# A decoder step on eight cores: the first token groups' sums and roots in a new order, four early taps moved to VectorE, and a smaller GpSimd share in the norms

## The chip, the cores and the metric

One Trainium2 chip, eight cores, one launch. Every core runs the same program; the time is that of the slowest core, in device microseconds (us). Engines: TensorE (PE) multiplies, VectorE (DVE), ScalarE (ACT) and GpSimd (POOL) do elementwise work, SyncE (SP) issues the transfers.

## The reference

Two layers, for a prompt of 1024 tokens and 8 short samples of 4 tokens each, D = 1024. Layer 0: root-mean-square norm, a projection to five parts of 512 channels, a gated convolution of 31 taps with a layernorm and SiLU beside a gated convolution of 3 taps, an output projection, then a SwiGLU feed-forward net of 2816. Layer 1: latent attention and a feed-forward net. The part that the change touches most:

```python
u = rmsnorm(x, g) @ w_in
a_val, a_gate, b_gate, c_gate, b_in = jnp.split(u, ...)
glu = a_val * sigmoid(a_gate)
a = silu(layernorm(causal_dwconv(apad, wa) + ba, lng, lnb))
z = c_gate * b_in
b = b_gate * causal_dwconv(zpad, wb)
out = concatenate([a, b]) @ w_out
```

## The kernel before

Each core computes layer 0 for the whole prompt and one sample (1028 tokens), and layer 1 for its own 128 prompt tokens and its sample. Tokens lie on the free axis in three groups g = 0, 1, 2 of 344, 344 and 340; channels lie on 128 partitions in eight chunks. A product in near-float32 is three matmuls per chunk: high by high, high by low, low by high. So ScalarE makes the high part of each weight block (`Stream.high`) and of the operand (`high_x`), GpSimd or VectorE makes the low part (`Stream.low`, `low_x`), and one block times one group is 24 matmuls on TensorE.

`front_stage` is the first stage: 20 weight blocks in the order CONV_SEQ (gate and value of the first part for i = 0 to 3, then the blocks of the second). The order on each engine is written out by hand; engines wait for each other by semaphores alone. Blocks 0 and 1 run group by group (`first_product(n, g)`), since the tokens are still landing. The norm's root is not needed for the products: it is multiplied in afterwards. For each group ScalarE squares the tokens (`square_x`, two halves), VectorE folds the squares (`fold_x`), TensorE sums them over partitions with a matrix of ones (`sum_x`, L542), ScalarE takes the root (`root_x`, L663), and VectorE inverts it (`invert_x`, L882). The squares of one group stand where those of the next will, so `square_x(g)` waits for `sum_x(g - 1)`. `scale_gate(0)` then multiplies gate block 0 with the inverse root (L860), ScalarE takes the sigmoid (L605), and TensorE's block 2 waits for the first of these, as it overwrites that bank.

After that, VectorE runs the 31 taps of channel chunk i (`convolve(i)`, L801 and L810), each 1024 tokens wide, once GpSimd has written the gated values (L740, L741). Some taps of chunks 1 to 3 are "early": ScalarE multiplies (`early_tap`, L639 and L646) and GpSimd adds (L768), queued between blocks. EARLY_TAPS gives their number for each chunk; three are queued behind each block from EARLY_FROM on. GATES_AT says in front of which tap VectorE scales the next gate. Ahead of block LN_SUMS (16) TensorE waits for the last chunk's sum (L560 waits for L920), for the layernorm.

`Norm` holds the shared steps of later norms. Its `shares` cuts the eight chunks in two: GpSimd takes the first POOL_SHARE of them, VectorE the rest, both for the residual add (kind "post", L239) and for the low part (kind "pre", L251). `high` on ScalarE is cut at the same place, so that GpSimd can start on its part. Of the kind "late" with a gain, VectorE does both parts (L246). `out_stage` uses the same constant for the low part of group 2.

Of the kernel before, what the change touches and what calls it, by code (L numbers as in the profile page):

```python
# [11 lines left out]
ALU = mybir.AluOpType  # L12
ACT = mybir.ActivationFunctionType
# [12 lines left out]
GROUPS = 3  # L26
# [51 lines left out]
class Norm:  # L78
# [4 lines left out]

    POOL_SHARE = 3

    def __init__(self, nc, ctx, c, tag, units, space=None, total=None, ready=None, folds=0):
        self.c, self.units, self.folds = c, units, folds
# [258 lines left out]
RAW = 3  # L348
# [26 lines left out]
def front_stage(nc, c, t):  # L375
# [3 lines left out]
    with ExitStack() as ctx:  # L379
# [28 lines left out]
        table_warm = sb("table_warm", [P, 1])  # L408
# [39 lines left out]
        sample_taps = chunk_sum[:, 0:CC * DEC_SEQ * TAPS_A].rearrange("p (k s w) -> p k s w", k=CC, s=DEC_SEQ)  # L448

        PER_BLOCK = 3  # L450
        EARLY_TAPS, EARLY_FROM = (0, 6, 9, 12), (0, 3, 5, 8)
        early = {}
        for i in range(CC):
            for w in range(EARLY_TAPS[i]):
# [1 line left out]
        early_order = sum((early[n] for n in sorted(early)), [])  # L456
        early_scratch = [mix[:, CC + 1 + j, 0:SEQ] for j in range(2)]

        GATES_AT = {(0, 7): 1, (0, 24): 2, (1, 14): 3}
        LATE_GATES = (2, 3)  # L460

        def early_adds(i, w):
# [49 lines left out]
        @block.tensor  # L512
        def _(pe):
            def sum_squares(pe, g):
                pe.wait_ge(squared, g + 1)
                for k in range(CC):
                    mm = pe.matmul(sum_bank[g][:, 0:c.widths[g]], c.ones[:], squares[g % 2][:, k, 0:c.widths[g]], start=(k == 0), stop=(k == CC - 1))
                mm.then_inc(summed2, 1)

            def first_product(n, g):  # L520
                if (n, g) == (0, 0):
                    pe.wait_ge(w0_first_lo, 1)
                else:
                    stream.wait(pe, n)
                out, at = bank[n][g][:, 0:c.widths[g]], c.groups[g]
                for k in range(DC):
                    if n == 0 and k % PER_QUARTER == 0:
                        pe.wait_ge(operand_lo, QUARTERS * g + k // PER_QUARTER + 1)
                    if (n, g, k) == (0, 0, DC // 2):
                        stream.wait(pe, 0)  # L530
                    pe.matmul(out, c.w_hi[n][:, k, :], c.hi[:, k, at], start=(k == 0), stop=False)
                    pe.matmul(out, c.w_hi[n][:, k, :], c.lo[:, k, at], start=False, stop=False)
                    mm = pe.matmul(out, c.w_lo[n][:, k, :], c.hi[:, k, at], start=False, stop=(k == DC - 1))
                mm.then_inc(done, 1)

            def sum_x(g):
                pe.wait_ge(constants_set, 3)
                pe.wait_ge(x_folded, 2 * g + 2)
                if g >= 2:
                    pe.wait_ge(x_root_set, g - 1)  # L540
                for k in range(2):
                    mm = pe.matmul(x_total[g % 2][:, 0:c.widths[g]], c.ones[:], first_squares[0][:, k, 0:c.widths[g]], start=(k == 0), stop=(k == 1))  # L542
                mm.then_inc(x_summed, 1)

            for g in range(GROUPS):
                first_product(0, g)
                if g == 1:
                    sum_x(0)
                first_product(1, g)
                if g == 2:  # L550
                    sum_x(1)
                    sum_x(2)

            for n in range(FIRST_BLOCKS, CONV_BLOCKS):
                if n == LN_SUMS:
                    for g in range(GROUPS):
                        pe.wait_ge(chunk_added, CC - 1)
                        if g > 1:
                            pe.wait_ge(mean_set, g - 1)
                        pe.matmul(mean_bank[g][:, 0:c.widths[g]], c.ones[:], chunk_sum[:, c.groups[g]], start=True, stop=True).then_inc(summed, 1)  # L560
                stream.wait(pe, n)
                for g in range(GROUPS):
                    if n >= FIRST_BLOCKS:
                        pe.wait_ge(taken, GROUPS * (n - 2) + g + 1)
                    stream.product(pe, bank[n % 2][g][:, 0:c.widths[g]], n, c, g).then_inc(done, 1)
                    if n == LN_SUMS:
                        if g < 2:
                            pe.wait_ge(mean_set, GROUPS - 1 + g)
                        else:
                            pe.wait_ge(root_set, 1)  # L570
                        sum_squares(pe, g)

        @block.scalar
        def _(act):
# [73 lines left out]
            def high_x(g, j):  # L648
                act.wait_ge(x_landed[g][j * len(x_landed[g]) // QUARTERS], 16)
                for k in range(j * PER_QUARTER, (j + 1) * PER_QUARTER):  # L650
                    ins = act.activation(c.hi[:, k, c.groups[g]], c.y[:, k, c.groups[g]], ACT.Copy, scale=c.param[:, ROW_MIX_PRE + k:ROW_MIX_PRE + k + 1])
                ins.then_inc(operand_hi, 1)

            def square_x(g):
                if g:
                    act.wait_ge(x_summed, g)
                for j in range(2):
                    act.activation(first_squares[j][:, :, 0:c.widths[g]], c.y[:, j * CC:(j + 1) * CC, c.groups[g]], ACT.Square).then_inc(x_squared, 1)
# [4 lines left out]
                act.activation(x_rstd[:, c.groups[g]], x_total[g % 2][:, 0:c.widths[g]], ACT.Sqrt, bias=c.eps[:, 0:1], scale=1.0 / D).then_inc(x_root_set, 1)  # L663

            act.wait_ge(constants_set, 3)
            act.copy(table_warm[:], c.eps[:, 0:1])
            act.wait_ge(w0_first_landed, 16)
            act.copy(c.w_hi[0][:, 0:DC // 2, :], c.raw[0][:, 0:DC // 2, :]).then_inc(w0_first_hi, 1)
            act.wait_ge(param_landed, 16)
# [9 lines left out]
                high_x(1, j)  # L679
            square_x(1)  # L680
            root_x(0)
            stream.high(act, 2)
            for j in range(QUARTERS):
                high_x(2, j)
            square_x(2)
            root_x(1)
            root_x(2)
# [14 lines left out]
        def _(pool):  # L702
# [22 lines left out]
                pool.memset(c.eps[:, j:j + 1], eps).then_inc(constants_set, 1)  # L725
            pool.memset(c.ones[:], 1.0).then_inc(constants_set, 1)
            pool.memset(zpad[0][:, 0:PAD_B], 0.0).then_inc(pads_set, 1)
            pool.wait_ge(stream.lo_set, 1)
            for n in range(1, RAW):
                stream.low(pool, n)  # L730
            pool.wait_ge(x_rstd_set, GROUPS)
            pool.memset(apad[:, :, 0:PAD_A], 0.0).then_inc(pads_set, 1)
            for n, (s, i) in enumerate(CONV_SEQ):
                if s == A_GATE:
                    wait_taken(pool, (A_GATE, i))
                    pool.tensor_tensor(sig[i % 2], sig[i % 2], x_rstd, ALU.mult).then_inc(sig_scaled, 1)
                if s == A_VAL:
# [49 lines left out]
        def _(dve):  # L787
# [63 lines left out]
                    dve.wait_ge(sample_b, SAMPLE_B[i])  # L851
                dve.tensor_tensor(mix[:, CC + i, at], bank[n % 2][g][:, 0:c.widths[g]], mix[:, CC + i, at], ALU.mult).then_inc(b_done, 1)

            def scale_gate(i):
                n = place[A_GATE, i]
                if i >= 2:
                    dve.wait_ge(glu_done, 2 * (i - 1))
                for g in range(GROUPS):
                    dve.wait_ge(done, done_count(n, g))
                    dve.tensor_tensor(sig[i % 2][:, c.groups[g]], bank[n % 2][g][:, 0:c.widths[g]], x_rstd[:, c.groups[g]], ALU.mult).then_inc(gate_scaled, 1)  # L860

# [31 lines left out]
            low_first_weights(1, stream.hi_set, 1, stream.lo_set)  # L893
            low_x(0, 2)
            low_x(0, 3)
            fold_x(0)
            for j in range(QUARTERS):
                low_x(1, j)
            fold_x(1)
            invert_x(0)  # L900
            for j in range(QUARTERS):
                low_x(2, j)
            fold_x(2)
            invert_x(1)
            invert_x(2)
            dve.wait_ge(x_rstd_set, GROUPS)
            scale_gate(0)
            dve.wait_ge(pads_set, 2)
            convolve(0)
            convolve(1)  # L910
# [1604 lines left out]
```

## Time and profile before

| | us |
|---|---|
| median of 3 runs | 1555.13 |
| lowest and highest run | 1551.32, 1575.58 |
| the profiled execution's own time | 1562.08 |
| its span (core 6, the slowest) | 1560.2 |
| busy in that span: PE, DVE, ACT, POOL | 1453.5, 638.7, 381.5, 417.7 |

A span runs from a core's first to its last instruction. The profiled execution is 1.9 us longer than its span, and 6.95 us longer than the median.

### The profile page before, as it was taken

Reading aid. Unit: us, or ns where it says so; the run is one execution under the profiler, and the core shown is the slowest. Engines: PE = TensorE matmul, PEld = TensorE weight load, DVE = VectorE, ACT = ScalarE, POOL = GpSimd, SP = SyncE. Lnnn points to the kernel's source line nnn. Section 1 sums busy time; section 2 is a strip of 40 time slices with the busy share of each in tenths; the row PEclk is TensorE's granted clock in tenths of the full one; section 3 lists DMA queues with packets and bytes.
Section 4 is the critical chain, followed back from the end, with each engine's and each line's share of the span. In section 5 each row is a group of like instructions: output and inputs, shape, how many; then the busy total and the mean of one; then the engine's idle time right before and its main releaser. Section 6 shows DMA issues by size and latency. Waiting matters only on the chain. (4 is left out here: it accounts for less than half of the span.)

```text
span 1560.2 us, 21391 instructions; the slowest of 8 cores (1541.0 to 1560.2 us)
## 1 busy us (share of the span) xinstructions
PE 1453.5 (93%) x9018; PEld 1387.8 (89%) x9018; DVE 638.7 (41%) x964; ACT 381.5 (24%) x600; POOL 417.7 (27%) x221
## 2 busy tenths in 40 slices
PE   5799979899899999999999999999998968888998
PEld 5799878898889999999999999999997856548998
DVE  5497986407653131322323132231337553222112
ACT  5235324324440202021120202112033222212001
POOL 1279981513321113131211303122144310001000
PEclk9899998999878899999999999999999988999999
DMA  6011111240201012020202202021120056109791
GB/s 195 28 39 33 41 42 40 83 134 1 68 28 41 28 55 66 22 77 15 68 28 55 68 28 68 27 56 30 52 68 14 1 181 202 44 0 316 253 295 41
DMA packets 80550, 114.31 MB, mean 73 GB/s; under 512 B 9092, under 2 KB 67208, under 8 KB 75464
## 3 DMA queue, kind: packets, MB, share of 16 engines
q1 hardware_dynamic: 80024, 107.71, 23.1%
q0 software_dynamic: 432, 5.24, 1.0%
q8 instruction: 72, 1.18, 0.3%
q14 instruction: 22, 0.18, 0.0%
HBM read 110.95 MB, written 1.99 MB: 72 GB/s over the span
## 5 line engine op out<-in xcount | busy, mean ns | idle before, releaser
L324 POOL TENSOR_TENSOR w_lo<-w_raw,w_hi 128x1024 fp32r<-128x1024 f32 x81 | 196.5, 2428 | 613.4 <-ACT w_hi L319 613.4
L63 PE MATMUL gate_bank<-operand_hi,w_hi 128*128 128x344 f32 (+1 forms) x560 | 183.1, 327 | 8.9 <-DVE operand_lo L246 3.7
L64 PE MATMUL gate_bank<-operand_lo,w_hi 128*128 128x344 f32 (+1 forms) x560 | 183.0, 327 | 0.0
L65 PE MATMUL gate_bank<-operand_hi,w_lo 128*128 128x344 f32 (+1 forms) x560 | 182.5, 326 | 0.0
L63 PE MATMUL up_bank<-operand_hi,w_hi 128*128 128x344 f32 (+1 forms) x536 | 174.4, 325 | 3.0 <-DVE operand_lo L251 3.0
L64 PE MATMUL up_bank<-operand_lo,w_hi 128*128 128x344 f32 (+1 forms) x536 | 173.9, 324 | 0.0
L65 PE MATMUL up_bank<-operand_hi,w_lo 128*128 128x344 f32 (+1 forms) x536 | 173.5, 324 | 0.0
L1501 DVE TENSOR_TENSOR summed<-summed,down_bank 128x344 f32<-128x344 f32 (+1 forms) x224 | 114.5, 512 | 97.3 <-PE down_bank L65 97.3
L63 PE MATMUL proj<-operand_hi,w_hi 128*128 128x344 f32 (+1 forms) x432 | 141.3, 327 | 9.6 <-POOL w_lo L324 5.4
L64 PE MATMUL proj<-operand_lo,w_hi 128*128 128x344 f32 (+1 forms) x432 | 140.0, 324 | 0.0
L65 PE MATMUL proj<-operand_hi,w_lo 128*128 128x344 f32 (+1 forms) x432 | 139.6, 323 | 0.0
L1381 ACT CAST hidden_hi<-hidden 128x344 fp32r<-128x344 f32 (+1 forms) x66 | 31.6, 479 | 416.9 <-DVE hidden L1483 416.9
L63 PEld LDWEIGHTS gate_bank<-operand_hi,w_hi 128*128 128x128 f32 x560 | 109.4, 195 | 10.8 <-issue 10.6
L810 DVE SCALAR_TENSOR_TENSOR tap_sum<-a_prompt,params,tap_sum 128x1024 f32<-128x1024 f32 x89 | 114.8, 1290 | 3.0
L1483 DVE TENSOR_TENSOR hidden<-up_bank,hidden 128x344 f32<-128x344 f32 (+1 forms) x66 | 34.0, 515 | 190.8 <-PE up_bank L65 189.0
L64 PEld LDWEIGHTS gate_bank<-operand_lo,w_hi 128*128 128x128 f32 x560 | 109.4, 195 | 0.1
L65 PEld LDWEIGHTS gate_bank<-operand_hi,w_lo 128*128 128x128 f32 x560 | 109.5, 196 | 0.0
L63 PEld LDWEIGHTS up_bank<-operand_hi,w_hi 128*128 128x128 f32 x536 | 103.5, 193 | 3.7 <-issue 3.3
L64 PEld LDWEIGHTS up_bank<-operand_lo,w_hi 128*128 128x128 f32 x536 | 103.5, 193 | 0.5
L65 PEld LDWEIGHTS up_bank<-operand_hi,w_lo 128*128 128x128 f32 x536 | 103.5, 193 | 0.0
L63 PEld LDWEIGHTS proj<-operand_hi,w_hi 128*128 128x128 f32 x432 | 83.0, 192 | 12.2 <-POOL w_lo L324 6.6
L319 ACT CAST w_hi<-w_raw 128x1024 fp32r<-128x1024 f32 x81 | 84.3, 1042 | 30.9 <-DMA w_raw<-in_conv_blocks 17.1
(346 smaller groups left out, 2926.9 us busy)
## 6 DMA issues: line engine op xcount, KB each, us to landing
w_raw<-in_conv_blocks SPq DMA_DIRECT2D x27, 512.0 KB, 5.9
w_raw<-in_w_ffn_gate SPq DMA_DIRECT2D x22, 512.0 KB, 4.9
w_raw<-in_w_ffn_up SPq DMA_DIRECT2D x22, 512.0 KB, 4.9
w_raw<-in_w_ffn_down SPq DMA_DIRECT2D x22, 512.0 KB, 3.5
w_gate<-in_own_gate_tiled SPq DMA_DIRECT2D x11, 1024.0 KB, 7.6
w_up<-in_own_up_tiled SPq DMA_DIRECT2D x11, 1024.0 KB, 10.8
w_down<-in_own_down_tiled SPq DMA_DIRECT2D x11, 1024.0 KB, 13.3
summed<-in_w_o_tiled SPq DMA_DIRECT2D x1, 4096.0 KB, 33.8
```

Source lines behind the costliest of these rows:

```text
L63: pe.matmul(out, w_hi(k), x_hi(k), start=(k == 0), stop=False)
L64: pe.matmul(out, w_hi(k), x_lo(k), start=False, stop=False)
L65: mm = pe.matmul(out, w_lo(k), x_hi(k), start=False, stop=(k == chunks - 1))
L319: act.copy(self.c.w_hi[self.slots(n)][:], self.c.raw[r][:]).then_inc(self.hi_set, 1)
L324: pool.tensor_tensor(self.c.w_lo[s][:], self.c.raw[r][:], self.c.w_hi[s][:].bitcast(F32), ALU.subtract).then_inc(self.lo_set, 1)
L810: dve.scalar_tensor_tensor(out=out, in0=apad[:, i, w:w + SEQ], scalar=wcol, in1=before, op0=ALU.mult, op1=ALU.add).then_inc(tap, 1)
L1381: act.copy(hid_hi[:, f % 2, c.groups[g]], hidden[:, c.groups[g]]).then_inc(hid_hi_set, 1)
L1483: dve.tensor_tensor(hidden[:, c.groups[g]], up_bank[g][:, 0:c.widths[g]], hidden[:, c.groups[g]], ALU.mult).then_inc(hidden_set, 1)
L1501: dve.tensor_tensor(out, out, part, ALU.add).then_inc(down_added, 1)
```

## The change

- `sum_x(g)` now stands behind `first_product(1, g)` for each g. Before, sum 0 stood a group of products later, and sums 1 and 2 stood together at the end.
- ScalarE's first, warming instruction is a square root instead of a copy; the weight block 2 is made high behind the third group's operand instead of ahead of it.
- The low part of weight block 1 moves from GpSimd to VectorE. GpSimd starts with block 2's, waits for the three sums where it waited for the three inverse roots, and multiplies the sigmoid of gate 0 by group instead of in one piece.
- VectorE inverts and scales gate 0 group by group: invert 0, scale, invert 1, scale, fold 2, invert 2, scale.
- Chunk 3 has 8 early taps instead of 12; the other four are taps of `convolve(3)`. Gates 1, 2 and 3 are scaled one, two and two taps earlier.
- POOL_SHARE is 2 instead of 3.

```diff
-    POOL_SHARE = 3
+    POOL_SHARE = 2
...
-        EARLY_TAPS, EARLY_FROM = (0, 6, 9, 12), (0, 3, 5, 8)
+        EARLY_TAPS, EARLY_FROM = (0, 6, 9, 8), (0, 3, 5, 8)
...
-        GATES_AT = {(0, 7): 1, (0, 24): 2, (1, 14): 3}
+        GATES_AT = {(0, 6): 1, (0, 22): 2, (1, 12): 3}
...
             for g in range(GROUPS):
                 first_product(0, g)
-                if g == 1:
-                    sum_x(0)
                 first_product(1, g)
-                if g == 2:
-                    sum_x(1)
-                    sum_x(2)
+                sum_x(g)
...
-            act.copy(table_warm[:], c.eps[:, 0:1])
+            act.activation(table_warm[:], c.eps[:, 0:1], ACT.Sqrt)
...
             root_x(0)
-            stream.high(act, 2)
             for j in range(QUARTERS):
                 high_x(2, j)
+            stream.high(act, 2)
             square_x(2)
...
-            pool.wait_ge(stream.lo_set, 1)
-            for n in range(1, RAW):
-                stream.low(pool, n)
-            pool.wait_ge(x_rstd_set, GROUPS)
+            pool.wait_ge(stream.lo_set, 2)
+            stream.low(pool, 2)
+            pool.wait_ge(x_summed, GROUPS)
...
-                if s == A_GATE:
+                if (s, i) == (A_GATE, 0):
+                    for g in range(GROUPS):
+                        pool.wait_ge(taken, g + 1)
+                        ins = pool.tensor_tensor(sig[0][:, c.groups[g]], sig[0][:, c.groups[g]], x_rstd[:, c.groups[g]], ALU.mult)
+                    ins.then_inc(sig_scaled, 1)
+                elif s == A_GATE:
...
-            def scale_gate(i):
+            def scale_gate(i, only=None):
...
-                for g in range(GROUPS):
+                for g in range(GROUPS) if only is None else (only,):
...
             low_x(0, 3)
+            stream.low(dve, 1)
             fold_x(0)
...
             fold_x(1)
-            invert_x(0)
             for j in range(QUARTERS):
                 low_x(2, j)
-            fold_x(2)
-            invert_x(1)
-            invert_x(2)
-            dve.wait_ge(x_rstd_set, GROUPS)
-            scale_gate(0)
+            for g in range(GROUPS):
+                if g == 2:
+                    fold_x(2)
+                invert_x(g)
+                dve.wait_ge(x_rstd_set, g + 1)
+                scale_gate(0, g)
             dve.wait_ge(pads_set, 2)
             convolve(0)
```

## Rows read from the trace of the kernel before

**Rows 1.** Cores: span, and mean granted TensorE clock as a share of 2.4 GHz
```profile
core 4: 1541.0 us, clock 0.972
core 6: 1560.2 us, clock 0.952
```

**Rows 2.** PE's waits: us in total, times, longest us
```profile
PE tap_sum L560 <- DVE summed L920: 9.9, 1, 9.9
...
PE up_bank L63 <- DVE operand_lo L251: 3.0, 1, 3.0
```

**Rows 3.** Timeline of PE: start us, us, what [idle before it <- its releaser]
```profile
26.36 0.58 PE L531 MATMUL proj<-operand_hi,w_hi 128*128 128x344 f32 x1
...
35.63 0.62 PE L531 MATMUL proj<-operand_hi,w_hi 128*128 128x340 f32 x1 [5.08 <-DVE operand_lo L868]
...
45.45 1.32 PE L542 MATMUL tap_sum<-a_prompt,ones_sb 128*128 128x344 f32 x4
51.98 2.60 PE L542 MATMUL tap_sum<-a_prompt,ones_sb 128*128 128x340 f32 x4 [5.21 <-issue]
58.69 0.62 PE L63 MATMUL proj<-operand_hi,w_hi 128*128 128x344 f32 x1 [4.11 <-ACT gates L605]
```

**Rows 4.** Timeline of ACT, start of the kernel
```profile
20.14 2.01 ACT L651 ACTIVATE operand_hi<-residual,params 128x344 fp32r<-128x344 f32 x4 [0.56 <-DMA residual<-in_x_turned]
26.82 2.60 ACT L658 ACTIVATE a_prompt<-residual 128x1376 f32<-128x1376 f32 x2 [4.67 <-PE tap_sum L542]
29.44 1.28 ACT L663 ACT_TABLE_LOAD   x1
...
32.11 3.87 ACT L651 ACTIVATE operand_hi<-residual,params 128x340 fp32r<-128x340 f32 x8
```

**Rows 5.** Timeline of DVE, start of the kernel
```profile
31.87 2.30 DVE L882 RECIPROCAL residual<-residual 128x344 f32<-128x344 f32 x1
34.08 4.31 DVE L868 SCALAR_TENSOR_TENSOR operand_lo<-residual,params,operand_hi 128x340 fp32r<-128x340 f32 x8
49.40 1.57 DVE L876 TENSOR_TENSOR a_prompt<-a_prompt 128x1360 f32<-128x1360 f32 x1 [11.01 <-ACT a_prompt L658]
...
66.81 1.35 DVE L801 TENSOR_SCALAR tap_sum<-a_prompt,params 128x1024 f32<-128x1024 f32 x1 [7.95 <-POOL a_sample L741]
```

**Rows 6.** Landings of the tokens: issues (x8, first and last start), us to landing
```profile
L477 SPq DMA_DIRECT2D residual<-in_x_turned x8: 433/672/2450, 1.7 to 11.0; - x8
...
DMA to landing us min/median/max: 6.5/9.8/14.2
```

**Rows 7.** Timeline of POOL, start of the kernel
```profile
32.29 2.35 POOL L324 TENSOR_TENSOR w_lo<-w_raw,w_hi 128x1024 fp32r<-128x1024 f32 x1 [14.55 <-ACT w_hi L319]
```

**Rows 8.** Timeline of DVE in the convolution
```profile
77.29 22.48 DVE L810 SCALAR_TENSOR_TENSOR tap_sum<-a_prompt,params,tap_sum 128x1024 f32<-128x1024 f32 x17
...
155.91 0.67 DVE L815 TENSOR_REDUCE summed<-summed 128x16 f32<-128x496 f32 x1 [8.03 <-POOL summed L749]
...
202.52 3.28 DVE L810 SCALAR_TENSOR_TENSOR tap_sum<-a_prompt,params,summed 128x1024 f32<-128x1024 f32 x1 [6.42 <-POOL summed L768]
...
236.22 1.22 DVE L920 TENSOR_TENSOR summed<-summed 128x1028 f32<-128x1028 f32 x1
```

**Rows 9.** Timeline of POOL in the convolution
```profile
101.63 2.42 POOL L736 TENSOR_TENSOR gates<-gates,residual 128x1028 f32<-128x1028 f32 x1 [4.59 <-ACT gates L605]
...
194.89 7.50 POOL L768 TENSOR_TENSOR summed<-summed 128x1024 f32<-128x1024 f32 x3
```

**Rows 10.** Timelines in the norms, DVE first, then POOL
```profile
416.79 4.56 DVE L167 TENSOR_TENSOR ffn_squares<-ffn_squares 128x1360 f32<-128x1360 f32 x2
...
1206.94 2.72 DVE L251 TENSOR_TENSOR operand_lo<-residual,operand_hi 128x1720 fp32r<-128x1720 f32 x1 [4.90 <-ACT operand_hi L229]
...
418.04 2.58 POOL L251 TENSOR_TENSOR operand_lo<-summed,operand_hi 128x1032 fp32r<-128x1032 f32 x1 [5.39 <-ACT operand_hi L229]
...
1200.13 4.16 POOL L239 TENSOR_TENSOR residual<-residual,summed 128x1032 f32<-128x1032 f32 x1 [2.40 <-DVE summed L212]
```

## Prediction

> **What bounds the kernel now.** I read the cores first: all eight run the same program; the slowest spans 1560.2 us, the fastest 1541.0, and the slow one has the lower granted clock [rows 1]. Then TensorE's list of waits over the whole span. TensorE is busy in 93% of it, so only its waits, and stretches at the low clock behind them, can be won. Most of what this edit can reach lies in the first 240 us: two gaps in the first two blocks, three short ones in mid-stage, and the wait of 9.9 us ahead of the layernorm [rows 2, 3]. Then the timelines of the four engines in that stretch, to see what releases each gap.
>
> At the start TensorE finishes the second group's products at 30.6 and waits to 35.6 for the third group's low part; sum 1 starts at 45.5, sum 2 only at 52.0, block 2 at 58.7 [rows 3]. The chain behind this: ScalarE has the second group's operand ready at 22.15, but its squares wait 4.67 us for sum 0, which stands a group of products late in TensorE's queue; then come the squares, a table load, a root, a weight block, and only at 32.1 the third operand [rows 4]. VectorE's fold of the third squares waits 11 us and starts at 49.4; its first tap starts at 66.81 [rows 5].
>
> From there VectorE, not TensorE, sets the stage's end: it runs taps without gaps at 22.48 / 17 = 1.32 us each, but waits for GpSimd twice, 8.0 us for the samples' taps and 6.4 for the early taps of chunk 3 [rows 8]. It then releases the layernorm's sums, for which TensorE has waited 9.9 us [rows 2]. So this stage is read on VectorE.
>
> **Part 1: the order at the start.** Sum 0 goes ahead of a group of products. Such a group ran from 26.36 to 30.55, first matmul slower, so about 3.9 us [rows 3]. VectorE also has block 1's low part ready some 0.4 us sooner, since nothing else is queued there. Sum 0, which released ScalarE at 26.8 [rows 4], ends at 26.8 - 3.9 - 0.4 = 22.5; ScalarE is free at 22.15. Squares 2.6: 25.1. Root 0.5, with the table load of 1.28 gone: 25.6. Third operand 3.9 [rows 4]: 29.5. Its tokens should be there: the last issue started at 11.0, the slowest landing took 14.2, so about 25 [rows 6]; the later bound is 32.1, where the operand did not wait, and would cost 4 to 6 us. Weight block 2 high, 1.0: 30.5. VectorE: fold 2.5 from 25.1: 27.6; third low part 4.0: 31.6. TensorE then has no gap ahead of the third group: its products start at 30.5 and not 35.6, and end at about 38.6.
>
> Here is the catch. GpSimd's low part of block 2 takes 2.35 us and starts the moment ScalarE is done with that block, as it did at 32.29 [rows 7]; now that is 30.5, in the middle of VectorE's eight small instructions. Where such two met, VectorE lost the length of GpSimd's instruction: a fold of 2.45 took 4.56 while a low part of 2.58 ran on GpSimd [rows 10]. Bounds: 0 and 2.35; I take 2.1 (4.56 - 2.45). Low part ends 33.8. Then two inversions and two scalings, 2 x (2.3 + 0.5) [rows 5]: 39.4; fold 2.5: 41.9. Sum 2 starts at 42.0 and not at 51.98. TensorE has by then been idle for 3.4 us; behind its idle 5.2 us sum 2 took 2.6 us, sum 1 straight behind products 1.3 [rows 3]. I take 2.6, bound 1.3. Root 0.55: 45.2. The table for the sigmoid 1.28, sigmoid 0.45: 47.0. Block 2 starts at 47.1: 11.6 us sooner.
>
> For VectorE's first tap: inversion and scaling of group 2 to 48.0, sigmoid 48.5, weight block 3 high 49.5, GpSimd's low part 2.4, gated values 2.4 + 0.3 (the multiply of a gate is as wide and took 2.42 [rows 9]): 54.7. The multiply by group costs nothing extra: two thirds of it run while ScalarE and VectorE do the last group. First tap: 66.8 - 54.7 = 12.1 us sooner. With neither collision nor low clock it is 12.1 + 2.1 + 1.3 = 15.5.
>
> The Trainium skill (ScalarE: Activation LUTs, section What ACT_TABLE_LOAD costs) gives a switch of table 2.66 us with its drain. The row has 1.28 and the root straight behind it, so the removed load is worth 1.28 here; by the page the start would win 1.4 us more at that place. The row decides.
>
> **Part 2: gates and taps.** Gate 2 is scaled two taps earlier, 2 x 1.32 = 2.6 us. GpSimd waited 4.59 us for it and has no such wait again before the samples' taps [rows 9], so its queue, and with it VectorE's wait of 8.0 that ends with the samples' taps, comes 12.1 + 2.6 = 14.7 us sooner. VectorE gets there in time (its own work is sooner by 12.1 at least): 5 to 7 us of that wait stay. The gate needs TensorE's block 4: nine groups of products of 3.8 to 3.9 behind 47.1, with about 2 for the low clock at their start (sum 2 took twice the time of sum 1 [rows 3]), is 83.3 to 84.2; the gate comes at 54.7 + 22 x 1.32 + 1.3 = 85.1. Only 1 to 2 us of slack: if TensorE is late, the 2.6 shrink to nothing, not below.
>
> GpSimd drops four adds of 7.50 / 3 = 2.5 us [rows 9] ahead of chunk 3's first tap: 10 us, more than the 6.4 VectorE waited there [rows 8]: that wait goes. VectorE gains four taps: +5.3. Late next would be TensorE's blocks 12 to 15, which GpSimd's low parts and, ahead of block 13, a load behind a store set; by the same shifts TensorE is through block 15 at about 211, VectorE releases the sums at 237.4 [rows 8] - 15.8 = 221.6. So VectorE still sets it.
>
> Stage sum: -12.1 - 2.6 - 6.4 + 5.3 = -15.8 us. All behind it in the stage moves along. Ends: -12.1 + 5.3 - 6.4 = -13.2 with no gain from the gate; -19.2 with the fast start.
>
> **Part 3: the share of two.** The residual add shows both engines in turn, not side by side: VectorE's five chunks took 1.95, GpSimd's three 4.16, that is 1.95 waited and 2.2 worked [rows 10]. With 6 and 2 it is 2.34 + 1.5: 0.3 less each time. The low part: VectorE's 2.72 for 1720 columns held some 0.75 of waiting for GpSimd's part; with two chunks GpSimd is done before the second high part is, so 2.34: 0.4 less, and the residual's 0.3 ahead of it, on a wait of 3.0 us that TensorE really had [rows 2, 10]. So -0.7 there, about as much again for the third group less 0.4 where VectorE's longer add stands ahead of the sums that TensorE waits for; -0.4 in the output stage; -0.5 in the feed-forward net's second group, where fold and low part are on the path [rows 10]; and +0.2 for the late unit, where VectorE has six chunks of 0.5 behind the last high part instead of five, less 0.3. Sum -1.7. Bounds -4 (all nine uses at 0.4) and +2 (VectorE's sixth chunk, 0.4, on the path five times).
>
> **Sum.** -15.8 - 1.7 = -17.5. Against the profiled execution: 1562.1 - 17.5 = 1544.6. Its time is 6.95 above the median, which I keep: 1555.1 - 17.5 = 1537.6.
>
> **Rivals.** First, the fast start: GpSimd gets in only between VectorE's runs, or the clock holds over the idle time. For it: VectorE's instructions there last 0.5 us each and follow closely, and sum 1 took 1.3. Against: 4.56 and 2.60 in the rows. Stage -19.2, in all -20.9: 1534. The Trainium skill (SBUF — State Buffer, SBUF: two separate sides) says that whoever starts first has the shared port pair for the whole instruction and the other blocks; a small instruction would thus hold GpSimd up briefly and then lose to it, which would keep my forecast.
>
> Second, the gain is taken back in mid-stage: TensorE's block 4 or the landing of the third tokens is later than I think, or GpSimd's queue is the limit for chunk 2 anyway. Then -13.2 or less, with the tokens 2 us late -11; norms at -1: 1542.
>
> Third, slower: the clock. The slowest core lost 19.2 us against the fastest at a mean clock of 0.952 against 0.972 [rows 1]. If the shorter idle ahead of the feed-forward net brings such a loss on that core once more, the result is -17.5 + 19.2 = +1.7: 1557. It decides from the point at which the extra loss passes 17.5 us. Against it: core 4 did the same work in the same run without it.
>
> Fourth, the edit does not do what it says: the square root's table lacks copy or square, so a load comes back. Behind the old load ScalarE did both with no load in between (the third operand follows [rows 4]), so at most 1.3 us: inside the range.
>
> **How the numbers follow.** Forecast 0.5 (own range 1533 to 1542), fast start 0.2, taken back 0.22, slower 0.04, a larger miss either way 0.04. Range 1529 to 1548: fast start with the norms at -4 on one side, taken back with norms at +2 and no gate gain on the other, each with 2 us for the median of a few runs. Two percent, about what a measurement of this kernel can tell from no change, is 31 us; faster by that needs nearly twice the forecast: 0.06. Slower by it needs the clock loss nearly three times over: 0.02. Within: 0.92.
>
> **What the profile after would show.** TensorE's gap of 5.1 us ahead of the third group gone; sum 2 near 42, block 2 near 47, first tap near 54.7; VectorE's third low part stretched to about 6 us beside GpSimd's; a wait of about 7 us at the samples' taps, none at chunk 3's first tap; the layernorm's sums near 221.6 with TensorE waiting about 10 us ahead; L239 on GpSimd at 3.8. If the first tap comes sooner but the layernorm's sums don't, part 2 is wrong; if both come and the end doesn't, the clock is.

## The result and the profile after

| | before | after |
|---|---|---|
| median, us | 1555.13 | 1541.74 (7 runs, 1533.33 to 1567.96) |
| ratio to before, run beside it | | 0.9891, 95% from 0.9855 to 0.9927 |
| span of the profiled execution's slowest core | 1560.2 | 1555.8 |

The change makes the kernel 1.1% faster: 0.9891 of 1555.1 is 17.0 us less, and by the interval between 11 and 23. The forecast was 17.5, and 1541.7 lies in its range of 1529 to 1548.

Cores, span and mean granted clock, of the changed kernel's profiled execution:

```profile
core 0: 1528.5 us, clock 0.974
...
core 6: 1555.5 us, clock 0.957
core 7: 1555.8 us, clock 0.954
```

In more than half of all executions a pair of neighbouring cores shows a lower granted clock for a stretch and ends anything from nothing to some 155 us behind the others, so the median of a few runs moves by more than the steps discussed here. Beside it I give the **mean span** of all cores with a granted clock of at least 0.965, over the runs of a kernel. It is 1527.5 ± 0.5 after and 1545.4 ± 0.4 before: 17.9 us less. The 1545.4 is from the 19 runs of the kernel before that were made beside four of the experiments (order alone, taps and gates alone, share of two alone, twelve early taps); beside the later ones it was 1546.4 ± 0.7 and 1546.4 ± 0.5. Each ± is one standard error with every core counted for itself, so it is rather too small, and a difference of 1 us between two kernels is not shown by it alone. Moments within a stage (first tap, layernorm's sums) are means over the eight cores of a profiled execution; rows are of one core, named each time.

**The start.** TensorE, core 7 of the changed kernel: start, length, what, [idle before it <- its releaser]. It answers to [rows 3].

```profile
30.34 0.58 PE L531 MATMUL proj<-operand_hi,w_hi 128*128 128x340 f32 x1
...
41.54 2.61 PE L542 MATMUL tap_sum<-a_prompt,ones_sb 128*128 128x340 f32 x4 [3.04 <-issue]
...
46.68 0.63 PE L63 MATMUL proj<-operand_hi,w_hi 128*128 128x344 f32 x1 [2.53 <-ACT gates L601]
...
219.66 3.79 PE L556 MATMUL tap_sum<-summed,ones_sb 128*128 128x344 f32 x6 [9.51 <-DVE summed L921]
```

The third group's products start at 30.3 without the wait of 5.08; sum 2 still pays for the idle time ahead of it with double its length. So it does on cores 3, 4, 6 and 7. On the other four it takes 1.4 to 1.6 behind the same idle time; core 2:

```profile
41.62 1.38 PE L542 MATMUL tap_sum<-a_prompt,ones_sb 128*128 128x340 f32 x4 [3.02 <-issue]
```

ScalarE on core 7, against [rows 4]: no wait ahead of the squares at 22.39, no table load there, and the third operand at 25.3 instead of 32.1. The load that remains stands ahead of the sigmoid.

```profile
22.39 2.59 ACT L654 ACTIVATE a_prompt<-residual 128x1376 f32<-128x1376 f32 x2
24.88 0.53 ACT L659 ACTIVATE residual<-tap_sum,rms_and_layer_eps 128x344 f32<-128x344 f32 x1
25.30 3.86 ACT L647 ACTIVATE operand_hi<-residual,params 128x340 fp32r<-128x340 f32 x8
...
44.75 1.28 ACT L601 ACT_TABLE_LOAD   x1
46.04 0.87 ACT L601 ACTIVATE gates<-gates 128x344 f32<-128x344 f32 x2
```

VectorE on the same core, from the start to the layernorm, against [rows 5, 8]:

```profile
27.43 6.10 DVE L868 SCALAR_TENSOR_TENSOR operand_lo<-residual,params,operand_hi 128x340 fp32r<-128x340 f32 x8
...
38.97 1.57 DVE L876 TENSOR_TENSOR a_prompt<-a_prompt 128x1360 f32<-128x1360 f32 x1
...
44.76 2.28 DVE L882 RECIPROCAL residual<-residual 128x340 f32<-128x340 f32 x1 [3.32 <-ACT residual L659]
...
54.27 1.35 DVE L801 TENSOR_SCALAR tap_sum<-a_prompt,params 128x1024 f32<-128x1024 f32 x1 [6.68 <-POOL a_sample L741]
...
97.70 2.08 DVE L810 SCALAR_TENSOR_TENSOR tap_sum<-a_prompt,params,summed 128x1024 f32<-128x1024 f32 x1
...
140.37 0.67 DVE L815 TENSOR_REDUCE summed<-summed 128x16 f32<-128x496 f32 x1 [7.67 <-POOL summed L749]
...
180.76 1.91 DVE L810 SCALAR_TENSOR_TENSOR tap_sum<-a_prompt,params,summed 128x1024 f32<-128x1024 f32 x1 [0.20 <-DVE summed L844]
...
218.38 1.22 DVE L921 TENSOR_TENSOR summed<-summed 128x1028 f32<-128x1028 f32 x1
```

Three things are to be seen. The third low part takes 6.10, and GpSimd's low part of block 2 lies inside it (first row below): seven of VectorE's eight instructions take 0.57 each, and the one that starts just behind GpSimd's takes 2.72. The second row is the residual add of the key norm, for part 3 of the prediction.

```profile
30.25 2.43 POOL L324 TENSOR_TENSOR w_lo<-w_raw,w_hi 128x1024 fp32r<-128x1024 f32 x1 [29.20 <-ACT w_hi L319]
...
1169.30 3.78 POOL L239 TENSOR_TENSOR residual<-residual,summed 128x688 f32<-128x688 f32 x1 [2.41 <-DVE summed L212]
```

The wait of 8.0 for the samples' taps is still there at 7.67. And at chunk 3's first tap the wait of 6.42 is gone, and the tap itself takes 1.91 where it took 3.28 [rows 8].

The tap's length goes by GpSimd's instruction beside it. GpSimd on core 7 of the changed kernel at the first taps of chunks 1 and 3, then on core 6 of the kernel before at that of chunk 3:

```profile
96.29 2.40 POOL L324 TENSOR_TENSOR w_lo<-w_raw,w_hi 128x1024 fp32r<-128x1024 f32 x1
...
179.16 2.42 POOL L775 TENSOR_TENSOR gates<-gates 128x1024 f32<-128x1024 f32 x1
```
```profile
202.33 2.38 POOL L324 TENSOR_TENSOR w_lo<-w_raw,w_hi 128x1024 fp32r<-128x1024 f32 x1
```

All three taps end 1.1 us behind the end of GpSimd's instruction. Before, the tap was released by one GpSimd instruction and started 0.2 us into the next; now it starts 1.4 and 1.6 us into one.

Here is what all kernels gave. Each ratio is to runs of the kernel before made beside it.

| kernel | mean span | ratio, 95% | first tap | layernorm's sums |
|---|---|---|---|---|
| before | 1545.4 ± 0.4 | | 66.5 | 237.2 |
| after | 1527.5 ± 0.5 | 0.9891 (0.9855 to 0.9927) | 53.8 | 219.2 |
| order alone | 1534.0 ± 0.4 | 0.9959 (0.9900 to 1.0018) | 53.8 | 224.2 |
| taps and gates alone | 1541.1 ± 0.8 | 1.0034 (1.0012 to 1.0055) | 66.4 | 232.1 |
| share of two alone | 1545.8 ± 0.7 | no interval | 66.5 | 237.2 |
| after, twelve early taps | 1530.7 ± 0.5 | 0.9894 (0.9858 to 0.9931) | 53.5 | 221.5 |
| after, share of three | 1528.5 ± 0.8 | 0.9850 (0.9756 to 0.9943) | 54.1 | 219.6 |
| after, old gates | 1529.6 ± 0.7 | 0.9876 (0.9802 to 0.9951) | 53.9 | 221.9 |
| after, no collision | 1525.1 ± 0.7 | 0.9820 (0.9727 to 0.9913) | 51.3 | 216.9 |
| after, fold first | 1524.8 ± 0.7 | 0.9860 (0.9748 to 0.9972) | 51.7 | 217.1 |
| after, both of these | 1523.5 ± 0.6 | 0.9829 (0.9756 to 0.9903) | 49.7 | 215.1 |
| after, six early taps in chunk 2 | 1524.9 ± 0.8 | 0.9882 (0.9789 to 0.9976) | 54.0 | 215.7 |
| after, both and six taps | 1521.3 ± 0.6 | 0.9810 (0.9748 to 0.9872) | 49.9 | 212.9 |
| after, folds behind | 1525.6 ± 0.5 | 0.9855 (0.9758 to 0.9951) | 53.8 | 219.3 |

### The profile page after: what moved, and what is told of

Read it like the earlier page. It is cut to its first block and busy times, and to the rows that moved or that the text cites. A ratio compares the mean times of both kernels' runs of the same rounds, so it can differ in the third digit from the quotient of the medians.

```text
span 1555.8 us, 21382 instructions; the slowest of 8 cores (1524.3 to 1555.8 us)
## 1 busy us (share of the span) xinstructions
PE 1457.6 (94%) x9018; PEld 1393.8 (90%) x9018; DVE 646.6 (42%) x969; ACT 376.3 (24%) x595; POOL 400.2 (26%) x218
## 5 line engine op out<-in xcount | busy, mean ns | idle before, releaser
L810 DVE SCALAR_TENSOR_TENSOR tap_sum<-a_prompt,params,tap_sum 128x1024 f32<-128x1024 f32 x93 | 119.9, 1290 | 3.2
L1471 DVE TENSOR_TENSOR hidden<-gate_bank,ffn_rstd 128x340 f32<-128x340 f32 x22 | 11.3, 512 | 191.8 <-PE gate_bank L65 191.8
L319 ACT CAST w_hi<-w_raw 128x1024 fp32r<-128x1024 f32 x81 | 84.3, 1042 | 25.6 <-DMA w_raw<-in_conv_blocks 13.6
```

What stands on the lines that cost most here:

```text
L319: act.copy(self.c.w_hi[self.slots(n)][:], self.c.raw[r][:]).then_inc(self.hi_set, 1)
L810: dve.scalar_tensor_tensor(out=out, in0=apad[:, i, w:w + SEQ], scalar=wcol, in1=before, op0=ALU.mult, op1=ALU.add).then_inc(tap, 1)
```

## The experiments

**The three parts, one at a time.** Order alone is the changed kernel with the three constants of before:

```diff
-    POOL_SHARE = 2
+    POOL_SHARE = 3
...
-        EARLY_TAPS, EARLY_FROM = (0, 6, 9, 8), (0, 3, 5, 8)
+        EARLY_TAPS, EARLY_FROM = (0, 6, 9, 12), (0, 3, 5, 8)
...
-        GATES_AT = {(0, 6): 1, (0, 22): 2, (1, 12): 3}
+        GATES_AT = {(0, 7): 1, (0, 24): 2, (1, 14): 3}
```

> Only the first groups' order (sums, roots, weight block 2, the low part of block 1, scaling by group); old taps, gates and share. If the order is worth what the trace after shows: first tap near 54.5 (before 66.8), the layernorm's sums near 237.5 - 12.5 = 225, time 12 to 13 us below the kernel before (ratio 0.992). Rival, GpSimd's queue swallows it: the first tap is as early, but VectorE's waits at the samples' taps and at chunk 3 grow and the sums come later than 230.

Measured: first tap at 53.8 (12.7 sooner), the sums at 224.2 (13.0 sooner), mean span 11.4 less. The start carries through the stage and, less 1.6, to the end.

Taps and gates alone is the kernel before with these two lines:

```diff
-        EARLY_TAPS, EARLY_FROM = (0, 6, 9, 12), (0, 3, 5, 8)
+        EARLY_TAPS, EARLY_FROM = (0, 6, 9, 8), (0, 3, 5, 8)
...
-        GATES_AT = {(0, 7): 1, (0, 24): 2, (1, 14): 3}
+        GATES_AT = {(0, 6): 1, (0, 22): 2, (1, 12): 3}
```

> Only EARLY_TAPS and GATES_AT of the change. Theory: gates 2.6 us, the wait of 6.4 at chunk 3 gone, four taps of 1.32 more: sums at 237.5 - 2.6 - 6.4 + 5.3 = 233.8, time 3.7 us less. Rival, the shared port counts as well: the first taps of chunks 1 and 3, which read two operands from SBUF, shrink from 3.3 to about 2 us since no GpSimd work meets them, and the sums come 2 us sooner still, at 232.

Measured: the sums 5.1 sooner, at 232.1 as the rival had it; mean span 4.3 less, yet a ratio of 1.0034. In every run of this kernel some pair of cores had the lowered clock, so the ratio speaks of those pairs; whether the edit brings that on is open.

Share of two alone is the kernel before with one constant changed:

```diff
-    POOL_SHARE = 3
+    POOL_SHARE = 2
```

> Only POOL_SHARE = 2. Theory: 1.7 us less (0.999), too small for the time; in the trace the residual adds on GpSimd near 3.85 instead of 4.15, VectorE's low part 2.3 instead of 2.7 in the key norm, and the wait of 3.0 us for it 0.7 shorter. Rival: VectorE's sixth chunk is on the path, and the time is up by 1 to 2 us.

Measured: mean span 1545.8 ± 0.7 against 1545.4 ± 0.4. No gain seen; the four runs (1552.2 to 1658.7) give no interval. By stretches of TensorE (median of eight cores, this kernel and before): output stage 101.0 and 102.0, feed-forward net to the key norm's first sum 751.8 and 751.5, from there to layer 1's own queries 86.2 and 85.7. The output stage gains 1.0, the two behind it give 0.8 back.

The three sum to -11.4 - 4.3 + 0.4 = -15.3 of the 17.9. The missing 2.6 carries an uncertainty of 1.5 from the five means, so an interaction is not shown. At the layernorm's sums there is none to be seen: 13.0 and 5.1 make 18.1 of the 18.0.

**Undoing one constant of the changed kernel.** Old gates:

```diff
-        GATES_AT = {(0, 6): 1, (0, 22): 2, (1, 12): 3}
+        GATES_AT = {(0, 7): 1, (0, 24): 2, (1, 14): 3}
```

> The changed kernel with the gates scaled at the old taps. Theory: GpSimd's queue is set by gate 2, so the samples' taps, chunk 2 and the layernorm's sums come 2.6 us later (samples' taps near 143, sums near 221.7), and the mean over undisturbed cores is 2.6 us up. Rival: the first tap of chunk 1 with its wait hides it, at most 1 us.

Measured: sums 2.7 later, mean span 2.1 longer. Twelve early taps:

```diff
-        EARLY_TAPS, EARLY_FROM = (0, 6, 9, 8), (0, 3, 5, 8)
+        EARLY_TAPS, EARLY_FROM = (0, 6, 9, 12), (0, 3, 5, 8)
```

> The changed kernel with 12 early taps of chunk 3 again. Theory: the wait at chunk 3's first tap comes back with some 6 us, and four taps fewer on VectorE give 5.3 back: net 1.1 us longer, or 2.4 with the port's share. Rival, GpSimd is not the limit there any more: no wait, and the kernel is 5 us faster than the changed one.

Measured: sums 2.3 later, as expected with the port's share; mean span 3.2 longer. VectorE, core 4 of twelve early taps, has the wait and the long tap of [rows 8] again:

```profile
185.32 3.27 DVE L810 SCALAR_TENSOR_TENSOR tap_sum<-a_prompt,params,summed 128x1024 f32<-128x1024 f32 x1 [6.41 <-POOL summed L768]
```

And core 4 of old gates shows the same at chunk 1, where the changed kernel has 2.08 and no wait:

```profile
99.86 3.31 DVE L810 SCALAR_TENSOR_TENSOR tap_sum<-a_prompt,params,summed 128x1024 f32<-128x1024 f32 x1 [1.49 <-POOL summed L768]
```

Share of three:

```diff
-    POOL_SHARE = 2
+    POOL_SHARE = 3
```

> The changed kernel with POOL_SHARE 3 again. Theory from the run with the share alone: what two chunks save in waits (residual add 3.78 for 4.16, wait ahead of the second group's key products 2.25 for 3.05) is given back by TensorE's low clock behind the feed-forward net's start (5.5 us for its first 24 products in place of 4.0) and by GpSimd's folds that now meet VectorE's third low part (3.88 for 2.70): the mean over undisturbed cores within 1 us of the changed kernel's 1527.5. Rival, the forecast: 1.7 us longer.

Measured: mean span 1528.5 ± 0.8, so the share is worth 1.0 ± 0.9 here, against -0.4 ± 0.8 in the kernel before. That tells neither from the other, and here not from the forecast's 1.7; the stages below do.

**The collision at the start.** GpSimd waits for VectorE's third low part:

```diff
+            pool.wait_ge(operand_lo, QUARTERS * GROUPS)
             stream.low(pool, 2)
```

> The changed kernel, but GpSimd's low part of block 2 waits until VectorE has made the third group's low part. Theory: that low part takes 4.0 us instead of 6.1, sum 2, block 2, the first tap (54.3) and the layernorm's sums (219) all come 2.1 us sooner, the mean over undisturbed cores 2 us less. Rival: nothing moves, since the eight small instructions are stretched by something else, or TensorE's low clock takes it back.

Measured: first tap 2.5 sooner, sums 2.3, mean span 2.4. The part beyond the collision's 2.15 fits sum 2, which now takes 1.38 on all eight cores, behind 0.9 to 1.3 us of idle time. VectorE, then GpSimd, on core 4 of this kernel: 3.95 and not 6.10, and GpSimd starts as it ends.

```profile
28.98 3.95 DVE L869 SCALAR_TENSOR_TENSOR operand_lo<-residual,params,operand_hi 128x340 fp32r<-128x340 f32 x8
...
33.08 2.41 POOL L324 TENSOR_TENSOR w_lo<-w_raw,w_hi 128x1024 fp32r<-128x1024 f32 x1 [32.03 <-DVE operand_lo L869]
```

**The fold ahead of the inversions**, so that sum 2 comes sooner:

```diff
+            fold_x(2)
             for g in range(GROUPS):
-                if g == 2:
-                    fold_x(2)
                 invert_x(g)
```

> The changed kernel, but VectorE folds the third squares before the two inversions. Theory: sum 2 follows the products without a gap at about 38.6 instead of 41.7, at the high clock (1.3 us instead of 2.6), the inversions lie beside it; block 2 near 42.5 instead of 46.7, first tap near 50.5, sums near 215.5: 3.5 to 4 us less. Rival: the second inversion and gate become the late ones (VectorE ends them at 41.5 either way), and only 2 us or fewer are won.

Measured: first tap 2.1 sooner, sums 2.1, mean span 2.7: less than the 3.5 to 4 of the theory. On TensorE of its core 4 the sum has no idle ahead of it and takes 1.30; block 2 follows at 43.56. Over the cores it starts 3.0 sooner than in the changed kernel:

```profile
39.73 1.30 PE L542 MATMUL tap_sum<-a_prompt,ones_sb 128*128 128x340 f32 x4
...
43.56 0.39 PE L63 MATMUL proj<-operand_hi,w_hi 128*128 128x344 f32 x1 [2.53 <-ACT gates L601]
```

VectorE of the same core shows what comes late next, the third inversion behind the second:

```profile
39.99 2.29 DVE L882 RECIPROCAL residual<-residual 128x344 f32<-128x344 f32 x1
42.74 2.27 DVE L882 RECIPROCAL residual<-residual 128x340 f32<-128x340 f32 x1
...
52.13 1.35 DVE L801 TENSOR_SCALAR tap_sum<-a_prompt,params 128x1024 f32<-128x1024 f32 x1 [6.57 <-POOL a_sample L741]
```

So the fold belongs between the first inversion and the second. With the wait of the run before:

```diff
+            pool.wait_ge(operand_lo, QUARTERS * GROUPS)
             stream.low(pool, 2)
...
-                if g == 2:
+                if g == 1:
                     fold_x(2)
```

> The changed kernel with both mends of the start: GpSimd's low part of block 2 behind VectorE's third low part, and the third fold behind the first inversion. Theory: low part 4.0 us, sum 2 straight behind the products near 38.7, second inversion beside it, block 2 near 42.5, first tap 50 to 50.5, sums near 215: 4 us less than the changed kernel. Rival: the third inversion waits for the second as in the run with the fold first, first tap near 51.2 and no more won than there.

Measured: first tap at 49.7, sums at 215.1, mean span 4.0 less than the changed kernel.

**GpSimd's queue as the limit of chunk 2.**

```diff
-        EARLY_TAPS, EARLY_FROM = (0, 6, 9, 8), (0, 3, 5, 8)
+        EARLY_TAPS, EARLY_FROM = (0, 6, 6, 8), (0, 3, 5, 8)
```

> The changed kernel with 6 early taps of chunk 2 instead of 9. Theory: GpSimd's queue sets when the samples' taps are ready (VectorE waits 7.7 us for them), so three adds of 2.5 us fewer take that wait away, three taps of 1.32 us more on VectorE cost 4.0: sums near 215.5 for 219.2, 3.5 us less over undisturbed cores. Rival: the queue waits for something else (gate 3, value block 3 from TensorE), the wait stays at 4 us or more and the sums come no sooner.

Measured: sums 3.5 sooner, mean span 2.6 less. VectorE on core 4: the wait for the samples' taps is down to 0.16. Chunk 2's first tap takes 1.28 and not 3.49, but the small bias add ahead of it takes 4.00 where the changed kernel has 1.66: the meeting with GpSimd has moved, not gone.

```profile
132.64 0.67 DVE L815 TENSOR_REDUCE summed<-summed 128x16 f32<-128x496 f32 x1 [0.16 <-POOL summed L749]
133.34 4.00 DVE L818 TENSOR_TENSOR summed<-summed,params 128x16 f32<-128x16 f32 x1
137.27 1.28 DVE L810 SCALAR_TENSOR_TENSOR tap_sum<-a_prompt,params,summed 128x1024 f32<-128x1024 f32 x1
```

Together with both mends of the start:

```diff
+            pool.wait_ge(operand_lo, QUARTERS * GROUPS)
             stream.low(pool, 2)
...
-                if g == 2:
+                if g == 1:
                     fold_x(2)
...
-        EARLY_TAPS, EARLY_FROM = (0, 6, 9, 8), (0, 3, 5, 8)
+        EARLY_TAPS, EARLY_FROM = (0, 6, 6, 8), (0, 3, 5, 8)
```

> Both mends of the start and 6 early taps of chunk 2. Theory: the two gains add, 4 + 3.7 us: sums near 211.5, mean over undisturbed cores near 1520 for 1527.5. Rival: TensorE, which waited 9.5 us ahead of the sums, becomes the late one through GpSimd's low parts and the load behind the store, and the sums come no sooner than 213.

Measured: 1528.7 median, ratio 0.981, the fastest of all. The sums come at 212.9 and not 211.5: chunk 3's first tap takes 2.92, mean of the cores, where the kernel with six early taps alone has 1.56, so the gains add up but for this meeting with GpSimd. TensorE's longest wait on its core 4, us in total, times, longest:

```profile
PE tap_sum L556 <- DVE summed L922: 11.4, 1, 11.4
```

TensorE waits longer than before [rows 2], so VectorE still sets the end of this stage. This kernel with the wait of the last experiment below added was not run.

**Where the smaller share's gain goes.** VectorE, core 0 of the changed kernel, in the key norm, second and third group, against [rows 10]:

```profile
1167.40 2.31 DVE L239 TENSOR_TENSOR residual<-residual,summed 128x2064 f32<-128x2064 f32 x1
1173.88 2.31 DVE L251 TENSOR_TENSOR operand_lo<-residual,operand_hi 128x2064 fp32r<-128x2064 f32 x1 [4.17 <-ACT operand_hi L229]
...
1188.80 3.88 DVE L251 TENSOR_TENSOR operand_lo<-residual,operand_hi 128x2040 fp32r<-128x2040 f32 x1 [4.11 <-ACT operand_hi L229]
```

The second group gains as forecast (2.31 against 2.72). The third takes 3.88; in the kernel before (VectorE, core 4) it took 2.70:

```profile
1205.98 2.70 DVE L251 TENSOR_TENSOR operand_lo<-residual,operand_hi 128x1700 fp32r<-128x1700 f32 x1 [4.82 <-ACT operand_hi L229]
```

GpSimd on core 0 of the changed kernel says why: it ends its two chunks at 1188.7, just as VectorE's part begins, and starts a series of its own, the folds of layer 1's weights. In the kernel before, its three chunks lasted into VectorE's part.

```profile
1187.05 1.64 POOL L251 TENSOR_TENSOR operand_lo<-residual,operand_hi 128x680 fp32r<-128x680 f32 x1 [0.87 <-ACT operand_hi L229]
1188.64 7.65 POOL L306 TENSOR_TENSOR w_raw<-w_raw,params 128x1024 f32<-128x1024 f32 x3
```

Share of two alone has the same 3.88, on VectorE of its core 0:

```profile
1205.12 3.88 DVE L251 TENSOR_TENSOR operand_lo<-residual,operand_hi 128x2040 fp32r<-128x2040 f32 x1 [4.10 <-ACT operand_hi L229]
```

Folds behind makes GpSimd wait for VectorE's third low part first:

```diff
+            pool.wait_ge(key_norm.lo_dve, G)
             for n in range(BLOCKS, BLOCKS + QC):
                 stream.fold(pool, n)
```

> The changed kernel, but GpSimd's folds of the query weights wait for VectorE's last low part in the key norm. Theory: that low part takes 2.3 us instead of 3.9, the third group's key products start 1.2 to 1.5 us sooner behind the second group's, and the stage between the feed-forward net's end and the latent stage is 1 to 1.5 us shorter. Rival: TensorE has its products behind it late anyway (low clock), and nothing moves.

Measured: from the key norm's first sum to layer 1's own queries 83.3 us against 86.1 in the changed kernel and 85.7 before (median of eight cores), mean span 1.9 less. That is about twice the expected 1 to 1.5. VectorE, core 2 of this kernel:

```profile
1187.69 2.28 DVE L251 TENSOR_TENSOR operand_lo<-residual,operand_hi 128x2040 fp32r<-128x2040 f32 x1 [4.12 <-ACT operand_hi L229]
```

TensorE, core 4 of the changed kernel, then core 2 of folds behind, where the third group's key products start:

```profile
1199.04 0.62 PE L63 MATMUL gate_bank<-operand_hi,w_hi 128*128 128x340 f32 x1 [2.80 <-DVE summed L1562]
```
```profile
1194.43 0.39 PE L63 MATMUL gate_bank<-operand_hi,w_hi 128*128 128x340 f32 x1 [1.35 <-DVE summed L1563]
```

They wait not for the low part itself but for VectorE's first read of finished banks (L1562), which stands behind it in VectorE's queue. In steps, median of eight cores: the second group's key products start 43.7 us behind the norm's first sum with the share of two, 44.2 with three. The third group's start 20.5 later in the changed kernel, 19.6 in the kernel before and 19.1 in folds behind. From there to layer 1's own queries it is 22.0, 21.9 and 20.5. So the smaller share wins 0.5 in the first step and loses 0.8 in the second. The wait that orders the engines wins 1.4 in the second, and 1.5 in the third, as the 48 products behind the shorter wait take 7.7 and not 9.2 on seven cores of eight.

A second place to look is TensorE's clock at the start of the feed-forward net. Its wait ahead of the first 24 products shrank from 2.9 to 2.5 us, but these products then take 5.5 to 5.6 us on all eight cores of the changed kernel, and took 4.0 on seven of the kernel before. Core 4 of before, then core 7 of after, in the six us behind that wait: busy time and count by engine (PE, PEld, DVE, ACT, POOL), granted clock, DMA share, GB/s.

```profile
398.00:404.00 6.00, 4.43 (x26) 4.08 (x27) 2.46 (x2) 3.64 (x3) 0.31 (x1) 1.00 0.80 215
```
```profile
382.00:388.00 6.00, 5.94 (x26) 5.80 (x27) 2.47 (x2) 3.64 (x3) 0.54 (x1) 0.72 0.69 169
```

It is not the share by itself: order alone, with the share of three and a wait of 3.0, has 4.02 on three cores and 5.55 on three others. Cores 0 and 4 of that one profile:

```profile
385.00:391.00 6.00, 4.53 (x26) 4.18 (x27) 2.46 (x2) 3.65 (x4) 0.69 (x1) 1.00 0.81 218
...
388.00:394.00 6.00, 6.00 (x29) 5.70 (x27) 2.47 (x2) 2.46 (x3) 0.00 (x0) 0.72 0.65 160
```

Old gates and the kernel with both mends of the start, with the share of two and a wait of 2.5, have 4.0 on five and six cores. Behind waits of this length either level comes; what decides it is open. Nor does it count at the end of the stage. Take the cores of all profiled executions that had no long stretch at 0.81 there. From its first product to the key norm's first sum the net takes 751.7 us on the 31 cores with fast first products, and 751.8 on the 73 with slow ones. So this is not where the share's gain went, against what was expected of the share of three.

## Why the prediction was right, and where it was not

**Part 1, right, with one step on half of the cores only.** On core 7: third operand at 25.3 (forecast 25.6), its products at 30.34 (30.5), low part done at 33.5 (33.8), sum 2 at 41.54 (42.0), block 2 at 46.68 (47.1), first tap at 54.27 (54.7); over the cores the first tap comes 12.7 sooner, forecast 12.1. The collision was chosen at 2.1 between 0 and 2.35, and taking it away shows 6.10 against 3.95, 2.15. The Trainium skill (SBUF — State Buffer, SBUF: two separate sides) has it that an instruction holds the shared port pair to its end, and the run agrees: GpSimd got in once, and the one of VectorE's eight instructions that met it took 2.72 and not 0.57. The rival fast start would have had the first tap 3.4 sooner still; it took two edits, which together gave 4.1. Sum 2 was taken at the low rate, 2.6. Behind an idle stretch of 3.0 us it was so on four cores; the other four had 1.4 to 1.6, and the mean of all is 2.0. That is the 0.6 by which the first tap came sooner than forecast, and in this step the fast start was half right.

The removed table load was counted at the row's 1.28. The Trainium skill (ScalarE: Activation LUTs, What ACT_TABLE_LOAD costs) adds a drain of 1.38; the start came 0.6 sooner than forecast and not 1.4, and behind the one load that is left there, from 44.75 for 1.28, the sigmoid starts at 46.04, so this trace shows no such drain.

**Part 2, right in mechanism, one term too small.** The gates give 2.7 at the sums (forecast 2.6). For the taps I had -6.4 + 5.3 = -1.1; undoing them costs 2.3. The mis-sized term is chunk 3's first tap: I left it at its length, but it shrank from 3.28 to 1.91, as less of GpSimd's instruction meets it; 0.2 of the wait stayed. That is the missing 1.2. Start 12.7, gates 2.7 and taps 2.3 make 17.7 of the 18.0 us by which the sums come sooner; forecast was 15.8. The wait for the samples' taps stayed, at 7.67 instead of 5 to 7. The prediction says that VectorE waits for GpSimd twice in this stage, but there is a third wait, at chunk 1's first tap; VectorE, core 6 of the kernel before:

```profile
111.64 3.31 DVE L810 SCALAR_TENSOR_TENSOR tap_sum<-a_prompt,params,summed 128x1024 f32<-128x1024 f32 x1 [1.48 <-POOL summed L768]
```

With the earlier gates it is gone and the tap takes 2.08, so VectorE reaches the samples' taps sooner by as much as GpSimd does. GpSimd ends that wait either way, so the overlooked one costs the sum nothing. TensorE waits 9.5 for the sums, forecast about 10. Six early taps in chunk 2 showed that this wait is GpSimd's queue.

**Part 3, wrong.** Forecast -1.7, measured +0.4 ± 0.8 alone and -1.0 ± 0.9 in the changed kernel. The step that failed is "about as much again for the third group": 0.3 less was forecast there, and it is 0.8 more. The terms ahead of it came about as forecast: L239 at 3.78 and L251 at 2.31, and TensorE's wait for that low part is 2.3 and not 3.0:

```profile
PE up_bank L63 <- DVE operand_lo L251: 2.3, 1, 2.3
```

But the third group's low part lost 1.2 where it was to gain 0.4, since GpSimd, freed earlier, started its next series, which meets it; folds behind shows it. I had read GpSimd's part only to its end and never what stands next in its queue. Nor had I read what TensorE waits for at the third group, VectorE's read behind that low part. The rest by stages, mean of the cores of all kernels without the long stretch at 0.81 in the stage, folds behind left out, share of two against three: output stage 101.2 and 102.6 (forecast 0.4 less), feed-forward net 751.7 and 751.9 (forecast 0.5 less), key norm 86.4 and 85.4 (forecast 1.0 less). In all 0.6 less instead of 1.7, and the key norm is where it went.

So two misses cancelled: 2.2 too little in the stage, and 1.8 too much behind it (-1.7 forecast, 17.9 less the 18.0 of the stage measured). That the total came within 0.4 of the forecast is luck. Of what lies behind the stage, the stretch from the layernorm's sums to the output stage is 0.7 longer in the changed kernel than before (61.3 against 60.6), but old gates, six early taps and both mends of the start have 60.3; nearly all cores whose clock stayed up there lie between 60.0 and 61.6, whatever the kernel, so no effect of the change is shown. The rival of a gain taken back in mid-stage did not occur, nor did the table load come back. The rival by the clock is not shown either: cores 6 and 7 end 27 us late, but in the kernel before a pair can end as late too (22 us behind the others in one run), and the comparison moved by 17.0.

## What to carry to other kernels

- When an engine is relieved, read one instruction further in its queue: what it starts early may meet the very work that it was to make room for. A wait that orders the two is cheap where the relieved engine has time.
- Where a series of short instructions on VectorE and one long one on GpSimd meet, add the long one's length to the series, and ask whether the long one could as well start behind it.
- When a wait for another engine goes away, price the instruction behind it again: the long first taps were long because of the same queue that kept them waiting.
- Read a step on every core before calling it right: the length of sum 2 differed between cores of one execution, 1.4 or 2.6.

## What the runs showed of the hardware

The granted clock falls to 0.81 for pairs of cores (0 and 1, 2 and 3, 4 and 5, 6 and 7), in another stretch from kernel to kernel: from about 405 to 565 us on cores 6 and 7 of the kernel before, from about 1380 to 1540 on the same cores of the changed one. In the changed kernel's last stage, 125 us from near its start, on core 0, then on core 7:

```profile
1397.00:1522.00 125.00, 124.27 (x1088) 123.88 (x1086) 25.55 (x77) 12.83 (x31) 0.00 (x0) 0.99 0.61 220
```
```profile
1401.00:1526.00 125.00, 124.82 (x907) 124.85 (x908) 21.77 (x65) 8.88 (x23) 0.00 (x0) 0.80 0.68 212
```

1088 matmuls against 907 at 0.99 and 0.80; the stage takes 22.5 to 22.8 us longer on cores 6 and 7. In the kernel with both mends of the start all four cores of one die had it at once; core 4 of them:

```profile
430.00:530.00 100.00, 100.00 (x570) 99.81 (x570) 27.86 (x49) 18.97 (x29) 23.67 (x10) 0.81 0.18 49
```

The Trainium skill (TensorE: Matmul & The Clock Gate, Part 1) has a limit of 13/16 of the clock, 0.81, for a whole die under dense matmuls. The size agrees with these rows and, in the kernel with both mends, so does the whole die. In the changed kernel cores 4 and 5 of the same die had 0.99 in that stage, so there it was a pair alone.
